# VectorE in place of ScalarE normalises the attention weights; the last rows are shifted by GpSimd and stored by SyncE, tile by tile

### Which function is being tuned?

```python
# layer 1, forgetting attention, for each block of 128 queries
logits = jnp.einsum('bqhd,bkhd->bhqk', qb, k).astype(jnp.float32) * scale
logits = logits + (cb[..., :, None] - c[..., None, :])
logits = jnp.where(kpos[None, :] <= qpos[:, None], logits, -jnp.inf)
p = jax.nn.softmax(logits, axis=-1).astype(v.dtype)
return jnp.einsum('bhqk,bkhd->bqhd', p, v)

# both layers, memory attention
logits = jnp.einsum('bqhd,bkhd->bhqk', q, k).astype(jnp.float32) * MEM_HEAD_DIM ** -0.5
p = jax.nn.softmax(logits, axis=-1).astype(v.dtype)
o = jnp.einsum('bhqk,bkhd->bqhd', p, v).reshape(B, T, D_MODEL)

# the end of each layer: (x - mean) * rsqrt(var + eps) * g + b
yp = post_norm(yp, hier_moe(yp, ...), ln_g[l, 2], ln_b[l, 2])
```

### What was edited?

VectorE multiplies the weights by the reciprocal in both attentions, where ScalarE did. In the memory attention the weights have four places in place of two, and flips, copies and value products run one step later. In the last layer norm GpSimd adds the shift of tiles 1 to 3 of five, VectorE that of the first and the last, and SyncE stores each tile when it is ready, in place of ScalarE.

```diff
-        MP = view(BIG, KT * T, 2, 256)
+        MP = view(BIG, KT * T + 2560, 4, 256)
...
+        SHIFTED = range(1, NT - 1)
...
# SyncE, at the end of its program
+            for n, t in enumerate(ORDER):
+                if n in SHIFTED:
+                    sp.wait_ge(S("z_shift"), n)
+                else:
+                    sp.wait_ge(S("z_rows"), NT + 1 + n // (NT - 1))
+                w = P if t < NCH else NS
+                sp.dma_start(o["y"][t * P:t * P + w, :], XT[0:w, t, :]).then_inc(S("st_out"), 16)
+            sp.wait_ge(S("st_out"), 16 * NT)
...
# TensorE, memory attention
-                        last = nc.tensor.transpose(bank(4 + u % 2)[:, k * P:(k + 1) * P], MP[:, u % 2, k * P:(k + 1) * P], ident)
+                        last = nc.tensor.transpose(bank(4 + u % 2)[:, k * P:(k + 1) * P], MP[:, u % 4, k * P:(k + 1) * P], ident)
...
-                for u in range(20):
+                for u in range(21):
                     if u < 16:
                         scores(u)
-                    if 2 <= u <= 17:
-                        flip(u - 2)
-                    if u >= 7 and (u - 7) % 4 == 0:
-                        values((u - 7) // 4)
+                    if 3 <= u <= 18:
+                        flip(u - 3)
+                    if u >= 8 and u % 4 == 0:
+                        values(u // 4 - 2)
                     if u in hooks:
                         hooks[u]()
...
# VectorE; link() lets it wait for its own instruction
-            def softmax_sum(pre, u, base):
+            def softmax_norm(pre, u, base, x):
                 dve.wait_ge(S(pre + "_p"), base + u + 1)
-                V.reciprocal(STAT[:, 3, u:u + 1], STAT[:, 2, u:u + 1]).then_inc(S(pre + "_rz"), 1)
+                link(V.reciprocal(STAT[:, 3, u:u + 1], STAT[:, 2, u:u + 1]))
+                V.tensor_scalar(x, x, STAT[:, 3, u:u + 1], None, ALU.mult).then_inc(S(pre + "_pn"), 1)
...
                             for u in (2 * v, 2 * v + 1):
-                                softmax_sum("fa", u, 0)
+                                softmax_norm("fa", u, 0, FP_[u % 4][:, 0:(v % NCH + 1) * P])
...
-                for u in range(20):
+                for u in range(21):
                     if u < 16:
                         softmax("ma", u, 16 * l, bank(6 + u % 2), NMEM, 1.0 / 16.0)
                     if 1 <= u <= 16:
-                        softmax_sum("ma", u - 1, 16 * l)
+                        softmax_norm("ma", u - 1, 16 * l, MP[:, (u - 1) % 4, :])
                     if u == 10:
                         max_m(l)
-                    if u >= 7 and (u - 7) % 4 == 0:
+                    if u >= 8 and u % 4 == 0:
                         for dt in range(2):
-                            t = 2 * ((u - 7) // 4) + dt
+                            t = 2 * (u // 4 - 2) + dt
                             dve.wait_ge(S("ma_o"), 8 * l + t + 1)
                             V.tensor_copy(O[:, t, 0:SEQ], bank(dt)).then_inc(S("ma_out"), 1)
...
-                    link(V.tensor_tensor(z, z, LNG[0:w, :], ALU.mult))
-                    V.tensor_tensor(z, z, LNB[0:w, :], ALU.add).then_inc(S("z_rows"), 1)
+                    scaled = V.tensor_tensor(z, z, LNG[0:w, :], ALU.mult)
+                    if n in SHIFTED:
+                        scaled.then_inc(S("z_gain"), 1)
+                    else:
+                        link(scaled)
+                        V.tensor_tensor(z, z, LNB[0:w, :], ALU.add).then_inc(S("z_rows"), 1)
...
# ScalarE, forgetting attention
-                    def normal(u):
-                        x = FP_[u % 4][:, 0:(u // 2 % NCH + 1) * P]
-                        act.wait_ge(S("fa_rz"), u + 1)
-                        A.activation(x, x, ACT.Copy, scale=STAT[:, 3, u:u + 1]).then_inc(S("fa_pn"), 1)
...
-                        for n in range(2):
-                            if v >= 1:
-                                flipped(2 * v - 2 + n)
-                            if v < 32:
-                                normal(2 * v + n)
+                        if v >= 1:
+                            flipped(2 * v - 2)
+                            flipped(2 * v - 1)
...
# ScalarE, memory attention
-                for u in range(18):
+                for u in range(19):
                     if u < 16:
                         act.wait_ge(S("ma_nm"), 16 * l + u + 1)
-                        if u >= 2:
-                            act.wait_ge(S("ma_t"), 16 * l + u - 1)
-                        A.activation(MP[:, u % 2, :], bank(6 + u % 2)[:, 0:NMEM], ACT.Exp, scale=1.0 / 16.0, bias=STAT[:, 1, u:u + 1],
+                        if u >= 4:
+                            act.wait_ge(S("ma_t"), 16 * l + u - 3)
+                        A.activation(MP[:, u % 4, :], bank(6 + u % 2)[:, 0:NMEM], ACT.Exp, scale=1.0 / 16.0, bias=STAT[:, 1, u:u + 1],
                                      accum_out=STAT[:, 2, u:u + 1]).then_inc(S("ma_p"), 1)
-                    if 1 <= u <= 16:
-                        x = MP[:, (u - 1) % 2, :]
-                        act.wait_ge(S("ma_rz"), 16 * l + u)
-                        A.activation(x, x, ACT.Copy, scale=STAT[:, 3, u - 1:u]).then_inc(S("ma_pn"), 1)
-                    if u >= 2:
-                        v = u - 2
+                    if u >= 3:
+                        v = u - 3
...
# ScalarE's stores at the end
-            for n, t in enumerate(ORDER):
-                act.wait_ge(S("z_rows"), NT + n + 1)
-                if t < NCH:
-                    store(o["y"][t * P:(t + 1) * P, :], XT[:, t, :])
-                else:
-                    store(o["y"][SEQ:T, :], XT[0:NS, t, :])
...
# GpSimd, at the end of its program
+            for n in SHIFTED:
+                z = XT[:, ORDER[n], :]
+                pool.wait_ge(S("z_gain"), n)
+                G.tensor_tensor(z, z, LNB, ALU.add).then_inc(S("z_shift"), 1)
```

### What did one profiled run look like?

One profiled execution on the slowest core, in us unless ns is written; L12 is line 12 of the kernel. 1 busy time (PEld: TensorE's weight loads), 2 busy tenths in 40 slices (PEclk: granted clock), 3 DMA queues, 4 the chain that ended last, 5 costly groups with the idle time before them and its releaser, 6 DMA issues.

```text
span 1632.0 us, 21643 instructions
## 1 busy us (share of the span) xinstructions
PE 1487.7 (91%) x8511; PEld 987.5 (61%) x8511; DVE 518.3 (32%) x1075; ACT 370.2 (23%) x854; POOL 203.3 (12%) x241
## 2 busy tenths in 40 slices
PE   7999999998998999998999989989998984989990
PEld 6888888874775333357888864448874673323330
DVE  1421144413264111124433334442513165111115
ACT  0111110223042111114100047650224023111113
POOL 0000000000002332221410000000000001344323
PEclk9999899999998999999999999989999995989995
DMA  7211331543566999875458687932435235989836
GB/s 297 79 52 55 105 127 52 206 180 130 206 243 229 357 398 383 318 307 210 151 201 334 234 340 289 340 139 118 181 104 206 104 139 212 364 343 392 343 129 170
DMA packets 84909, 357.73 MB, mean 219 GB/s; under 512 B 21834, under 2 KB 25450, under 8 KB 58178
## 3 DMA queue, kind: packets, MB, share of 16 engines
q1 hardware_dynamic: 50336, 271.23, 43.5%
q0 software_dynamic: 23584, 48.03, 8.7%
q10 hardware_dynamic: 10889, 37.10, 5.8%
HBM read 403.97 MB, written 33.11 MB: 268 GB/s over the span
## 4 chain that ended last, share of the span: by engine, by line
PE 79%; DVE 6%; DMA 6%; ACT 5%; issue 3%; POOL 1%; POOLq 0%; ACTq 0%; SPq 0%; DVEq 0%
PE PS L625 75%; DMA MKV<-in_moe_w_gu,OVR 3%; PE PS L1180 2%; DMA W<-y_rows,SLOT 1%; DVE EX L1261 1%; DMA O<-in_moe_w_down,OVR 1%; PE PS L706 1%; DVE SM L1318 1%; PE PS L957 1%; ACT BIG L2143 1%; PE PS L1041 1%; ACT TOK L2085 1%; ACT BIG L2148 1%; ACT TOK L2091 1%; ACT X L1928 0%
## 5 line engine op out<-in xcount | busy, mean ns | idle before, releaser
L625 PE MATMUL PS<-X,W 128*128 128x260 f32 x1264 | 290.4, 386 | 13.3 <-DMA W<-in_ab_w_in 9.1
L625 PEld LDWEIGHTS PS<-X,W 128*128 128x128 f32 x1264 | 240.1, 191 | 53.5 <-issue 12.6
L625 PE MATMUL PS<-O,W 128*128 128x260 f32 x1024 | 230.6, 386 | 2.4 <-DVE O L1638 1.6
L625 PEld LDWEIGHTS PS<-O,W 128*128 128x128 f32 x1024 | 195.0, 191 | 37.6 <-issue 3.4
L1866 ACT ACTIVATE BIG<-PS 128x512 f32<-128x512 f32 (+2 forms) x161 | 75.1, 466 | 303.5 <-PE PS L625 209.2
L625 PE MATMUL PS<-W,BIG 128*64 128x512 f32 x512 | 117.1, 611 | 2.0 <-DVE BIG L1766 2.0
L2362 POOL TENSOR_TENSOR SM<-SM,O 128x5 f32<-128x5 f32 x2 | 0.4, 196 | 833.6 <-DVE SM L1716 833.6
L1771 DVE SCALAR_TENSOR_TENSOR BIG<-BIG,SM,PS 128x256 f32<-128x256 f32 x32 | 15.4, 480 | 250.4 <-ACT BIG L2217 250.4
L625 PE MATMUL PS<-MKV,BIG 128*64 128x512 f32 (+1 forms) x384 | 90.9, 523 | 1.0 <-ACT BIG L1866 1.0
L625 PEld LDWEIGHTS PS<-W,BIG 128*64 128x64 f32 x512 | 36.8, 141 | 71.4 <-issue 71.4
L625 PE MATMUL PS<-W,TMP 128*16 128x512 f32 (+2 forms) x512 | 76.5, 556 | 0.0
(11 more groups left out here) (326 smaller groups left out, 1856.4 us busy)
## 6 DMA issues: line engine op xcount, KB each, us to landing
W<-in_moe_w_gu SPq DMA_DIRECT2D x64, 1024.0 KB, 10.4
TMP<-in_moe_w_down SPq DMA_DIRECT2D x32, 1024.0 KB, 10.2
W<-in_fox_kt SPq DMA_DIRECT2D x64, 512.0 KB, 5.7
W<-in_fox_v SPq DMA_DIRECT2D x64, 512.0 KB, 6.3
W<-in_mem_kt SPq DMA_DIRECT2D x16, 1024.0 KB, 9.0
W<-in_cache_mem_v SPq DMA_DIRECT2D x16, 1024.0 KB, 8.1
y_rows<-BIG ACTq DMA_DIRECT2D x32, 512.0 KB, 9.0
W<-in_mem_wkv SPq DMA_DIRECT2D x13, 1024.0 KB, 4.9
```

Of the source, the lines that this page charges most:

```text
L625: return nc.tensor.matmul(out, lhsT, rhs, start=start, stop=stop, **kw)
```

### How fast was the old version?

| | |
|---|---|
| time, median of 3 runs | 1625.09 us (1618.97 to 1628.69) |
| profiled execution: time; span | 1634.04 us; 1632.0 us |
| TensorE (PE) busy | 1487.7 us, 91% |
| VectorE (DVE) busy | 518.3 us, 32% |
| ScalarE (ACT) busy | 370.2 us, 23% |
| GpSimd (POOL) busy | 203.3 us, 12% |
| memory attention of layer 0, 355 to 402 us: PE, DVE, ACT busy | 41.12, 15.12, 20.82 of 47 us |
| forgetting attention, 965 to 1094 us: PE, DVE, ACT busy | 116.73, 59.45, 91.25 of 129 us |
| memory attention of layer 1, 1222 to 1269 us: PE, DVE, ACT busy | 40.98, 15.26, 21.90 of 47 us |
| the end, 1589 to 1632 us: PE, DVE, ACT busy | 2.22, 20.72, 15.75 of 43 us |

### What happened to the run time?

Faster: a run takes 1.1% less time than it did.

The changed kernel takes 1606.61 us (median of 4 runs, 1600.85 to 1608.62) against 1624.15 us for the kernel before beside it (1618.97 to 1628.69): a ratio of 0.9887, 95% interval 0.9848 to 0.9927. It is 1.1% faster.

The account below looks back on a forecast made before the run. TensorE was taken as nearly the limit in the memory attention, its waits bounding the attentions' savings at 11 + 6 us. Savings of 8 + 4 + 3 = 15 us took 1625 to 1610 us, range 1601 to 1620.

Parts of the forecast that it names:

- 8 us in the two memory attentions: Memory attentions, one per layer: VectorE normalising, with four places and later flips, removes TensorE's waits for ScalarE; 8 us saved.
- 4 us in the forgetting attention: Forgetting attention: of TensorE's 6.4 us of waits for the normalisation in 129 us, 4 us are saved.
- 3 us at the end: Last layer norm: shifts leaving VectorE and stores no longer behind ScalarE's last activation save 3 us; gathers' arrivals limit part.
- the bound, 11 us for both attentions: Memory attentions: TensorE's waits for normalisation, 5.2 us in 47 us each, allow at most about 11 us of saving.
- may also run at a higher clock once gaps close: Attentions: a little of TensorE's work may gain clock speed beyond the waits removed; no size given.
- The cycle through the exponential: Forgetting attention: scores, maximum, exponential, next scores bypass the normalisation, so this longer cycle and its 3.1 us of waits stay.
- The rival, VectorE's order: Attentions: in-order VectorE delays the next maximum by 0.2 us in 96 normalisations, adding 19 us: 1641 us; chance of slower 0.05.
- three shifts of 1.23 us leave VectorE: Last layer norm: GpSimd, with time between tiles, takes three shifts of 1.23 us off VectorE; part of 3 us saved.
- The early stores: Kernel's end: five stores left ScalarE's queue only behind its last activation; changing this counted within the 3 us saved.

### Why was the prediction right in the time and wrong in one of its terms?

The forecast was 1610 us as a sum of three savings: 8 us in the two memory attentions, 4 us in the forgetting attention, 3 us at the end. Measured were 1606.6 us, a ratio of 0.9887 (0.9848 to 0.9927) to the kernel before. By stage the traces show 14.5 us, 7.6 us and, at the end, a loss of 2.7 us. In TensorE's idle time the two attention terms were nearly right: it fell by 9.1 us in the two memory attentions and 3.7 us in the forgetting attention, 12.8 us where 12 us were forecast. The other 9.3 us are TensorE's busy time for the same matmuls, a term to which the prediction gave no number.

**The main cause of the gain: TensorE's flips in the three attentions no longer wait for the normalised weights.** Before, TensorE waited 5.2 us in a memory attention of 49.95 us and 6.4 us in the forgetting attention of 135.95 us for ScalarE's multiplication; in the changed kernel these waits are gone but for the last flips of the forgetting attention, which waited 2.6 us for it and now wait 2.1 us for a copy; the stages take 42.72 us each and 128.32 us. With the shifts at the end put back on VectorE, and the attentions as changed, the kernel took 1600.69 us, a ratio of 0.9826 (0.9789 to 0.9862): the attentions carry all of the gain.

**Memory attention: right mechanism, size too small.** The prediction took the wait for the multiplication as the bound, 11 us for both attentions, and subtracted for the drain. The measured 14.5 us exceed that bound. TensorE's idle time kept to it: it fell by 4.55 us in each. Its busy time fell by 2.7 us in each for the same matmuls. 1.7 us of these are the last value product: before, it came behind 2.5 us in which TensorE had worked 0.8 us and ran at a granted clock of 0.72 (5.39 us); now it runs at 1.00 (3.70 us). Of the two levels, 1.2 and 2.4 GHz, TensorE spent a part of that stretch at the lower one before, and none of it after. 0.7 us more lie in the flips (6.7 us before, 6.0 us after). The prediction named the clock ("may also run at a higher clock once gaps close") and put no number to it.

**Memory attention: which part earned it.** The prediction credited the move to VectorE, with the four places and later flips as its help. The runs show two remedies for one wait. With ScalarE normalising as before, but four places and flips one step later, the stage took 43.12 us; with VectorE normalising, but two places and the flips as before, 44.18 us; with both 42.72 us, with neither 49.95 us. A flip needs weights that are ready when TensorE comes to it; a step more of distance gives that as well as a faster path.

**Forgetting attention: right mechanism, size too small.** 4 us were taken of a wait of 6.4 us, and 7.6 us came. There the move itself counts: with ScalarE multiplying again, ahead of its copies instead of between them, the stage took 136.23 us, and TensorE's flips waited 9.0 us for the copies instead. Whether flips one step later would have done in this stage, as in the memory attention, no run shows. ScalarE's load alone is not the cause: with a useless copy put where the multiplication stood, and VectorE normalising, the stage took 129.49 us, only 1.2 us more, though the copies put 20 of the 27.6 us back on ScalarE that the change had taken off it. What stands in the flips' chain counts, not how busy the engine is. The cycle through the exponential stayed, as forecast: TensorE waited 5.9 us for it before and 6.7 us after (the prediction's 3.1 us was the wait in every second step only). TensorE's idle time fell by 3.7 us, close to the 4 us. Its busy time fell by 3.9 us, 2.8 us of it in the flips (26.8 us before, 24.0 us after). The stage's granted clock did not rise (0.94 before, 0.93 after), so the clock is not shown to be the cause; how much is the modelling of matmul ends stays open.

**The rival, VectorE's order, did not come true.** By it, reciprocal and multiplication stand ahead of the next maximum on VectorE and cost 19 us, 1641 us in all. VectorE's busy time in the forgetting attention did rise, from 60.81 to 84.50 us of 128, and the multiplication took 0.29 to 0.49 us, inside the 0.2 to 0.4 us forecast but for the largest. But VectorE's maxima still waited 29.9 us for TensorE's scores, 41.4 us before, so it had the time; TensorE's wait for the exponential grew by only 0.8 us.

**The end: the step that failed is "three shifts of 1.23 us leave VectorE" taken as VectorE's time saved.** While GpSimd adds (2.34 us a tile), VectorE's next operation with two tensors in SBUF stands still until GpSimd has finished. That was the product of 128x1 (negated mean times inverse root) that ends a tile's inversion, 1.74 to 1.80 us against 0.16 us, and ScalarE's last step waits for it. Three such stalls of 1.6 us cost 4.9 us; the end grew by 2.7 us, from 19.70 to 22.41 us, so by estimate (4.9 - 2.7) the shifts' removal would by itself have been worth about 2.2 us, near the 3 us forecast. Put back on VectorE, the shifts made the end take 19.03 us. Written with one tensor input, the small product took 0.21 us in the middle of GpSimd's addition, and the stall moved to the sum of the next tile (2.30 and 2.67 us against 1.2), with a tile every 4.83 us against 4.97. So it is the two-input form that stalls, and VectorE's two-input work on a tile (sum and gain) and GpSimd's work add up: 1.21 + 1.23 + 2.34 = 4.78 us. The Trainium skill, on the page SBUF — State Buffer, section "Who interferes with whom", says that VectorE fetches a second SBUF input through the read interface that it shares with GpSimd, and that the shared ports are an exclusive lock. The traces agree for the product: its stall ended at 1591.65 us, GpSimd's addition at 1591.64 us.

**The early stores earned nothing that shows.** From VectorE's last operation to the end of the span it takes 3.70 us before and 3.69 us with the tiles stored one by one. In the other traces with SyncE's stores it takes 3.03 to 5.18 us, and the spread is that of a wait of SyncE for TensorE's queue at the end of the program, 0.2 to 2.3 us; without it, 2.8 to 2.9 us are left in each of the five, for the last tile's store.

The right total is thus part luck: the attentions gave 22.1 us where 12 us were forecast, and the end took 2.7 us where 3 us were to come. What is left, 19.4 us against a forecast of 15, is two errors that partly cancel.

### What carries over to other kernels?

When one engine waits for a chain through others, count the gap and also what the gap does to that engine's clock: closing 4.55 us of gaps in a stage of 50 us gave 7.23 us, 1.7 us of it by the clock of the stage's last products. Before moving work between engines to close such a wait, try one more step of distance and the buffers for it; in the memory attention it earned 6.8 of 7.2 us without moving anything. In the forgetting attention, where the multiplication stood between two other duties of the same engine, putting it first there won nothing and moving it won 7.6 us; more distance was not tried. An addition given to GpSimd was not free for VectorE while both read SBUF: add their times up unless VectorE's work beside it has one input.

### What did the runs show of the hardware that was not expected?

- A VectorE product of one column by one column took 1.74 to 1.80 us beside a GpSimd addition of 128x1024, and 0.16 us elsewhere. A reciprocal (0.16 us) and the same product written as a multiplication by a per-partition scalar (0.21 us) ran through such an addition undisturbed. A stalled sum of 128x1024 ended 1.08 us after GpSimd, where alone it takes 1.22 us, so a little of it was done by then.
- The stalled time is shown as busy time of VectorE: its busy time at the end rose from 14.34 to 15.80 us though it had three operations of 1.23 us fewer. A busy share does not tell work from a stall; a duration that differs from the same instruction's elsewhere does.
